# High parts of v and of the attention output: six copies per layer moved from ScalarE to GpSimd

## The edit

GpSimd makes the high part of v for pairs 1, 2 and 3 with a copy of its own ahead of the subtraction that makes the low part, and the high part of the output for pairs 0, 1 and 2 likewise. A drain stands between each copy and its subtraction. ScalarE keeps v of pair 0 and the output of pair 3; the other copies, their waits and the semaphore counts that went with them leave it.

```diff
--- before.py
+++ after.py
@@ -541,7 +541,16 @@
                     pool.drain().then_inc(q_ready, 1)
 
                 def v_rest(hp):
-                    pool.wait_ge(vh_ready, PAIRS * l + hp + 1)
+                    if hp:
+                        if hp >= 2:
+                            pool.wait_ge(pv_done, 4 * (PAIRS * l + hp - 1))
+                        else:
+                            pool.wait_ge(k_normed, PAIRS * l + 1)
+                        pool.tensor_copy(vv[hp % 2][:, :, 0::3, :],
+                                         qkv[hp][:, :, QKC:QKV].rearrange("p t (h q) -> p t h q", h=2))
+                        pool.drain()
+                    else:
+                        pool.wait_ge(vh_ready, l + 1)
                     pool.tensor_tensor(vv[hp % 2][:, :, 1:3, :],
                                        qkv[hp][:, :, QKC:QKV].rearrange("p t (h q) -> p t h q", h=2),
                                        vv[hp % 2][:, :, 0::3, :].bitcast(F32), ALU.subtract).then_inc(v_ready, 1)
@@ -564,7 +573,8 @@
                     pool.drain().then_inc(o_scaled, 1)
 
                 def output(hp):
-                    pool.wait_ge(oh_ready, PAIRS * l + hp + 1)
+                    pool.tensor_copy(oTh[:, hp, :], of[:])
+                    pool.drain()
                     pool.tensor_tensor(oTl[:, hp, :], of[:], oTh[:, hp, :].bitcast(F32), ALU.subtract).then_inc(o_ready, 1)
 
                 pool.wait_ge(y_sent, 16 * (BLOCKS * l + BLOCKS))
@@ -941,14 +951,8 @@
                     act.wait_ge(qk_ss, PAIRS * l + last)
                     act.activation(ast[:, first:last], ast[:, first:last], ACT.Sqrt, bias=eps[:], scale=1.0 / QK).then_inc(qk_rms, 1)
 
-                def v_high(hp):
-                    if hp >= 2:
-                        act.wait_ge(pv_done, 4 * (PAIRS * l + hp - 1))
-                    elif hp:
-                        act.wait_ge(k_normed, PAIRS * l + 1)
-                        act.wait_ge(q_ready, PAIRS * l + 1)
-                        act.wait_ge(v_ready, PAIRS * l + 1)
-                    copy(vv[hp % 2][:, :, 0::3, :], qkv[hp][:, :, QKC:QKV].rearrange("p t (h q) -> p t h q", h=2))\
+                def v_high():
+                    copy(vv[0][:, :, 0::3, :], qkv[0][:, :, QKC:QKV].rearrange("p t (h q) -> p t h q", h=2))\
                         .then_inc(vh_ready, 1)
 
                 def turned(hp, i):
@@ -994,7 +998,7 @@
                         squared(i)
                     if i == 8:
                         root(0, 2)
-                        v_high(0)
+                        v_high()
                 for i in range(4):
                     turned(0, i)
                 for a in range(STEPS + 2):
@@ -1021,8 +1025,6 @@
                     if a < STEPS and hp + 1 < PAIRS:
                         if 3 <= u < 7:
                             turned(hp + 1, u - 3)
-                        if u == 7:
-                            v_high(hp + 1)
                     elif a < STEPS and u in (1, 3, 5):
                         split(l, S_UP + u // 2)
                     if a >= UNITS and u == 1:
@@ -1031,8 +1033,6 @@
                         scales(hp - 1)
                     if a >= UNITS and u == 4:
                         other(hp - 1, 1)
-                    if a >= 2 * UNITS and u == 0:
-                        output(hp - 2)
                 scales(PAIRS - 1)
                 other(PAIRS - 1, 1)
                 act.wait_ge(y_sent, 16 * (BLOCKS * l + BLOCKS))
@@ -1569,7 +1569,7 @@
                     tt(of[:], of[:], Rn[:], MUL).then_inc(o_scaled, 1)
 
                 def output(hp):
-                    dve.wait_ge(oh_ready, PAIRS * l + hp + 1)
+                    dve.wait_ge(oh_ready, l + 1)
                     tt(oTl[:, hp, :], of[:], oTh[:, hp, :].bitcast(F32), SUB).then_inc(o_ready, 1)
 
                 squares(0)
```

## The computation

```python
def attend(qi):
    s = jnp.einsum('bqhd,bkhd->bhqk', qi, k, preferred_element_type=jnp.float32) * scale
    p = jax.nn.softmax(s, axis=-1)
    return jnp.einsum('bhqk,bkhv->bqhv', p.astype(v.dtype), v)
...
branch_a = attn @ w_attn_up[l]
```

## The kernel as it stood

| | |
|---|---|
| median of three runs | 1561.96 us (1561.47 to 1562.22) |
| profiled execution | 1561.71 us, span 1559.9 us |
| TensorE matmul busy | 1524.7 us (98%) |
| VectorE busy | 867.1 us (56%) |
| ScalarE busy | 605.4 us (39%) |
| GpSimd busy | 580.9 us (37%) |

### Its profile

How to read it: one execution, slowest core, us unless ns; L and a number is a source line. 1 busy time by engine, 2 the same in 40 slices (tenths; PEclk the granted TensorE clock), 3 DMA queues, 4 the chain that set the end, 5 groups by cost and what they waited for, 6 DMA issues and landing times.

```text
span 1559.9 us, 20858 instructions
## 1 busy us (share of the span) xinstructions
PE 1524.7 (98%) x8216; PEld 1206.8 (77%) x8216; DVE 867.1 (56%) x1208; ACT 605.4 (39%) x1023; POOL 580.9 (37%) x298
## 2 busy tenths in 40 slices
PE   8999999999999999999999899899999999999999
PEld 3545887878788778888778788787887888888887
DVE  5999867677448975855224771686763222112210
ACT  5553168743452232233333123787334222122220
POOL 0000044454443454344344233444444444443441
PEclk9999999999999999999999899999999999999999
DMA  6568710232242344344428532003322222222222
GB/s 244 171 206 304 270 55 1 59 105 80 95 137 82 135 152 166 86 161 154 120 95 300 194 122 88 28 1 95 100 90 97 93 95 95 95 95 95 95 95 81
DMA packets 73200, 188.32 MB, mean 121 GB/s; under 512 B 23568, under 2 KB 32144, under 8 KB 69008
## 3 DMA queue, kind: packets, MB, share of 16 engines
q1 hardware_dynamic: 41664, 144.13, 27.1%
q10 hardware_dynamic: 31440, 42.87, 8.6%
HBM read 154.47 MB, written 32.51 MB: 120 GB/s over the span
## 4 chain that ended last, share of the span: by engine, by line
PE 79%; DVE 12%; DVEq 4%; ACT 3%; issue 2%; DMA 1%; SPq 0%; ACTq 0%
PE ps L1697 23%; PE ps L1698 23%; PE ps L1699 23%; PE ps L1846 2%; PE ps L2006 1%; PE ps L1752 1%; PE ps L1823 1%; DVE work L1112 1%; DVEq L1281 1%; PE ps L2015 1%; PE ps L2035 1%; PE ps L1791 1%; PE ps L2036 1%; PE ps L1837 1%; DVEq L1239 1%
## 5 line engine op out<-in xcount | busy, mean ns | idle before, releaser
L511 POOL TENSOR_TENSOR wl<-stage,wh 128x1024 fp32r<-128x1024 f32 x204 | 511.9, 2513 | 868.1 <-ACT wh L603 672.7
L603 ACT ACTIVATE wh<-stage 128x1024 fp32r<-128x1024 f32 x210 | 220.4, 1055 | 330.7 <-PE ps L1699 230.9
L1697 PE MATMUL ps<-xg2h,wh 128*128 128x512 f32 x704 | 280.7, 399 | 2.9 <-DVE act L1669 2.9
L1698 PE MATMUL ps<-xg2l,wh 128*128 128x512 f32 x704 | 278.9, 396 | 0.0
L1699 PE MATMUL ps<-xg2h,wl 128*128 128x512 f32 x704 | 278.9, 396 | 0.0
L1697 PEld LDWEIGHTS ps<-xg2h,wh 128*128 128x128 f32 x704 | 132.6, 188 | 36.0 <-issue 4.2
L1698 PEld LDWEIGHTS ps<-xg2l,wh 128*128 128x128 f32 x704 | 132.7, 189 | 32.1 <-issue 0.5
L1699 PEld LDWEIGHTS ps<-xg2h,wl 128*128 128x128 f32 x704 | 132.6, 188 | 32.0
L1697 PE MATMUL ps<-hidh,wh 128*128 128x512 f32 x352 | 139.7, 397 | 0.6 <-DVE X L1684 0.6
L1698 PE MATMUL ps<-hidl,wh 128*128 128x512 f32 x352 | 139.2, 395 | 0.0
L1699 PE MATMUL ps<-hidh,wl 128*128 128x512 f32 x352 | 139.2, 395 | 0.0
(11 more groups left out here) (275 smaller groups left out, 2786.0 us busy)
## 6 DMA issues: line engine op xcount, KB each, us to landing
stage<-in_stream SPq DMA_DIRECT2D x210, 512.0 KB, 3.2
CPTR<-ctd_scr ACTq DMA_DIRECT2D x6, 1664.0 KB, 7.7
slabs<-in_stream SPq DMA_DIRECT2D x17, 512.0 KB, 5.6
InT<-in_scr ACTq DMA_DIRECT2D x6, 1024.0 KB, 6.3
ctd_scr<-CPp SPq DMA_DIRECT2D x4, 1152.0 KB, 7.9
ctd_scr<-CPp ACTq DMA_DIRECT2D x4, 1152.0 KB, 6.6
in_scr<-BPI SPq DMA_DIRECT2D x4, 1024.0 KB, 5.1
in_scr<-BPI ACTq DMA_DIRECT2D x4, 1024.0 KB, 3.9
```

Of the source, the lines that this page charges most:

```text
L511: pool.tensor_tensor(wl[:, s, :], stage[:, (n - RAW) % STAGES, :], wh[:, s, :].bitcast(F32), ALU.subtract).then_inc(wl_ready, 1)
L603: return act.activation(o, i, ACT.Copy, **kw)
L1697: pe.matmul(o, wt[0], x[0], start=start, stop=False)
L1698: pe.matmul(o, wt[0], x[1], start=False, stop=False)
```

## Forecast, written ahead of the run

No attention-loop engine is free for long, TensorE the busiest; ScalarE's gain and the buffer-release loss sum to -0.6 to +0.4 us over two layers, so no change: 1561.8 us, 8 in 10 between 1558.6 and 1565.0 us.

## On the chip

The edit hardly moved the run time (+0.15%).

The changed kernel is slower by a little: 1563.64 us (median of 20 runs, 1560.22 to 1569.8) against 1561.38 us for the kernel before on the same chips (1558.89 to 1564.1). The ratio is 1.0015, with a 95% interval from 1.0008 to 1.0022: 2.3 us, 1.2 to 3.4 us by the interval.

The account below looks back on a forecast made before the run.

Parts of the forecast that it names:

- The gain on ScalarE: Attention loop: a third to half of TensorE's exponential waits won, plus earlier v parts, 0.7 to 1.0 us per layer.
- The hidden copies: At pair 2's v and output copies (268.09, 269.94 us), TensorE runs without a gap, so ScalarE's delay is hidden.
- The loss: Pair 0's output-buffer release: GpSimd's copy and drain move VectorE's addition about 0.9 us; 0.7 to 0.9 us lost per layer.
- The later outputs: Outputs after pair 0: GpSimd's copy is about a wash, since GpSimd waited for ScalarE there; no size given.
- The strongest way to slower: GpSimd copy of 1.29 us holds addition 1.5 us, delays keys and queries: about 2 us per layer net; slower 0.15.

## Review

### Why the prediction was wrong

The prediction let a gain on ScalarE and a loss at one buffer cancel; only the loss came. That 1563.64 us still lies inside the predicted range, 1558.6 to 1565.0 us, is luck: the range was wide enough for the loss alone. The main cause of the measured 2.3 us is one wait, once per layer. The output of a pair of heads lies in one buffer, and VectorE may add the next pair's output into it only when GpSimd has made the low part of this one. GpSimd's new copy stands ahead of that subtraction and delays it, while ScalarE had made the same copy of pair 0's output at 269.94 us, more than 4 us before GpSimd came to the subtraction at 274.73 us. VectorE's addition waited 0.67 us for it before and 1.66 us (layer 0) and 1.33 us (layer 1) after the change, and the stretch of the loop that holds it grew by 0.92 and 0.56 us, 1.48 us in all. With that one copy put back on ScalarE, and the other five of each layer left on GpSimd, the kernel took 1560.97 us against 1561.01 us before; with that copy made twice it took 1567.36 us.

- **The gain on ScalarE: the step that failed.** The prediction took a third to a half of TensorE's 1.9 us of waiting for exponentials as won, with a little from v parts that come earlier: 0.7 to 1.0 us per layer. The gain measured nothing: with five of six copies off ScalarE and the wait for the buffer nearly as before, the loop took 57.11 and 56.97 us against 56.93 and 56.95 us. The trace shows why: the copy of v for pair 2 came behind an exponential and ahead of one that had to wait for VectorE's maximum anyway. Taken away, it leaves 0.58 us of waiting for that maximum, and the next exponential starts at the same place, 0.03 us behind the end of the maximum in both kernels. A wait of TensorE for an exponential is not a wait for the copy that stands near it: the one that ended at 268.24 us was for the exponential that ScalarE had started at 267.41 us, ahead of the copy, which began at 268.09 us. The same holds for the other three of layer 0, which end at 247.38, 285.67 and 297.86 us: none of the moved copies stands right ahead of the exponential waited for, which started at 246.55 us behind ScalarE's table load of 1.28 us, and at 284.84 and 297.03 us behind the high part of the probabilities. The v parts that GpSimd no longer waits for were worth under 0.1 us to the buffer: the addition waited 0.60 us in layer 1 with that one copy put back, 0.68 us before, and the loop was no shorter.
- **The hidden copies: right, with one misread.** The prediction said that TensorE was busy with other matmuls where a v copy and an output copy stood (268.09 and 269.94 us), so that ScalarE's delay there was hidden. It took both for copies of pair 2; by the program's order the output copy there is that of pair 0, the very one whose move costs the time. It should have kept to the hidden delay for the other copies. Behind pair 1's second addition stood the copies of v of pair 3 and of the outputs of pairs 1 and 2, and layer 0's loop takes 27.17 us from there with and without them on ScalarE.
- **The loss: right in kind and nearly in size.** It was said that the addition would move by 0.9 us and that 0.7 to 0.9 us would arrive per layer; 0.92 and 0.56 us did, 0.74 us in the mean. Layer 0's figure holds some 0.33 us of a gap on GpSimd that no one foresaw (told at the end); with the outputs alone moved, which is without that gap, 0.68 and 0.66 us arrived. GpSimd's copy was put at 0.65 us and the drain at 0.2 us; the copy measured 0.61 us, against 1.28 us for the subtraction, which started 0.76 us after the copy did. The Trainium skill (GPSIMD Engine Reference, 4.1 Engine selection) has two-input elementwise operations about twice as slow on GpSimd as on VectorE and one-input ones roughly at line rate; this trace agrees on the second input, whose absence halves the time.
- **The later outputs: right.** It was said that the copy would be about a wash there, since GpSimd had waited for ScalarE's copy. For pair 2's output GpSimd's subtraction starts 2.20 us after its scaling of that output in place of 2.06 us (0.79 us of which was that wait). VectorE's next addition shows a longer wait for GpSimd, 1.16 us in place of 0.18 us, mostly because the instruction ahead of it no longer waits 1.02 us for ScalarE; it starts only 0.14 us later in the loop, and that is paid back at once: the one after it waits 3.22 us for ScalarE in place of 3.36 us, and starts no later in the loop.
- **The strongest way to slower** was a copy as long as the subtraction, priced at 2 us per layer net, more than its own delay of 1.5 us less the gain, by a delay of keys and queries that was given no number. The copy was short; the time was slower without that, since no gain stood against the loss. With pair 0's copy made twice, 1.51 us of GpSimd ahead of the subtraction, layer 1's loop lost 1.33 us against the kernel before and layer 0's 2.98 us, some 1.3 us of it behind a fall of TensorE's clock.

What stays open is the rest of the 2.3 us. The loops account for 1.48 us, which lies within the interval of 1.2 to 3.4 us, so that nothing more need be there; one pair of executions cannot tell, since between the two loops they differ by 4.64 us, of which a collision of VectorE with a GpSimd subtraction at 543.89 us (3.42 us for an instruction that took 1.22 us) is one part. In the profiled executions of the five kernels that stretch took 711.17 us (before), 715.81 us (changed), 712.60 us (first output put back), 712.14 us (outputs alone) and 713.62 us (first copy twice) in one execution each, so that chance and a share of the change cannot be told apart there.

### What to carry to other kernels

Work taken off a busy engine gains only what that engine's next critical instruction can use: look whether it would have started earlier, or whether its other input (here a maximum from VectorE) comes at the same time. Work given to an engine that is half idle can cost nearly in full where a consumer is already waiting for that engine's next result, here 0.67 us: of 0.76 us put ahead of it, 0.68 and 0.66 us arrived with the outputs alone moved. Whether it arrives depends on what the consumer waits for next: behind pair 2's output a start 0.14 us later went into a wait of over 3 us for ScalarE. A copy with a place in the order where nobody waits can go; one ahead of a buffer's release can not, unless a longer wait follows.

### What the runs showed that was not expected

A longer wait of TensorE was followed, in one execution, by a fall of its clock that cost more time. With GpSimd's copy of pair 0's output made twice, TensorE waited 2.15 us in layer 0 and 1.82 us in layer 1. The busy times of that kernel behind these waits (layer 0 in three stretches, one of them the wait, then layer 1):

```profile
277.40:279.50 2.10, 0.04 (x1) 0.00 (x0) 2.10 (x5) 0.59 (x2) 0.00 (x0) 1.00 0.00 0
279.60:284.10 4.50, 4.50 (x23) 4.08 (x24) 3.38 (x6) 3.08 (x7) 0.99 (x1) 0.62 0.01 2
284.50:288.00 3.50, 3.50 (x26) 3.05 (x24) 3.44 (x7) 2.99 (x8) 3.16 (x4) 1.00 0.00 0
...
1052.70:1057.20 4.50, 4.41 (x33) 4.04 (x34) 4.26 (x8) 3.95 (x10) 0.91 (x1) 1.00 0.00 0
```

In layer 0 the granted clock falls to a mean of 0.62 in the 4.5 us behind the wait, and 23 matmuls start where layer 1 has 33 in as long a time; products of 512 columns start 0.43 us apart (282.38, 282.81, 283.24 us) and 0.23 us apart again once the clock is back (284.81, 285.04 us), the 1.2 GHz and 2.4 GHz levels. Some 1.1 us of layer 0's loss is this: from the second addition to the third reciprocal took 6.23 us (282.27 to 288.50 us) in place of 5.17 us in layer 1 (1055.45 to 1060.62 us), and the rest of the loop behind it took 22.23 us in place of 22.01 us. The 1.40 us wait in the changed kernel was followed by no such fall. The length of one wait does not settle it, though: ahead of layer 1's loop, waits of 1.00 and 1.03 us in the changed kernel (ending at 1003.64 and 1006.28 us) were followed by a granted clock of 0.58 and 0.56 in the next two stretches of 2 us, while in the kernel before the clock stayed at 1.00 behind waits of 1.00 and 1.01 us for the same matmuls. That the wait brought the fall about is therefore not shown.

GpSimd also lost some 0.34 us in layer 0, in all three kernels in which it copies v. Its scaling of queries for pair 3 stood 0.58 us (0.57 us with the copy made twice) behind the instruction before it, as against 0.24 us in the same kernel's layer 1 and in both kernels whose v stays with ScalarE. In the changed kernel, layer 0 and layer 1:

```profile
264.90 1.47 POOL L525 TENSOR_TENSOR QW<-qkv,ast 128x768 f32<-128x768 f32 x1 [0.58 <-issue]
...
1038.22 1.47 POOL L525 TENSOR_TENSOR QW<-qkv,ast 128x768 f32<-128x768 f32 x1 [0.24 <-issue]
```

It is the difference between the two layers' waits (1.66 and 1.33 us in the changed kernel, 0.94 and 0.60 us with pair 0's copy put back, 2.42 and 2.09 us with it made twice). The profile names no releaser for it, and its cause was not tried.
